# Sliding-window weights turned by VectorE and DMA instead of TensorE, and multiplied with V one body later

**Profiler page.** One profiled execution on the slowest core, in us unless ns is written; L12 is line 12 of the kernel. 1 busy time (PEld: TensorE's weight loads), 2 busy tenths in 40 slices (PEclk: granted clock), 3 DMA queues, 4 the chain that ended last, 5 costly groups with the idle time before them and its releaser, 6 DMA issues. The chain is left out here.

```text
span 2113.0 us, 30619 instructions
## 1 busy us (share of the span) xinstructions
PE 2103.0 (100%) x9926; PEld 1757.0 (83%) x9926; DVE 1434.4 (68%) x2688; ACT 964.9 (46%) x1855; POOL 191.5 (9%) x197
## 2 busy tenths in 40 slices
PE   9999999999999999999999999999999999999999
PEld 7888888888888888888888888888888888888887
DVE  6677777777633578888888733677777676769432
ACT  6444444445423445555555533544454545446221
POOL 0101111113011010000000112200000000003000
PEclk9999999999999999999999999999999999999999
DMA  7334434346635523333223734532434334345742
GB/s 231 95 86 115 111 109 109 109 110 194 180 81 138 152 80 89 89 89 88 85 83 84 229 108 119 165 107 75 121 93 130 85 101 115 102 114 154 212 116 69
DMA packets 393778, 249.55 MB, mean 118 GB/s; under 512 B 15104, under 2 KB 366592, under 8 KB 393728
## 3 DMA queue, kind: packets, MB, share of 16 engines
q1 hardware_dynamic: 384992, 241.17, 40.1%
q10 hardware_dynamic: 8736, 7.74, 1.4%
HBM read 210.33 MB, written 24.12 MB: 111 GB/s over the span
## 5 line engine op out<-in xcount | busy, mean ns | idle before, releaser
L637 PE MATMUL pp<-act_hi,w_hi 128*128 128x512 f32 x2304 | 904.1, 392 | 3.4 <-DVE w_lo L611 1.3
L639 PE MATMUL pp<-act_hi,w_lo 128*128 128x512 f32 x2304 | 897.9, 390 | 0.0
L638 PE MATMUL pp<-act_lo,w_hi 128*128 128x512 f32 x2304 | 897.8, 390 | 0.0
L611 DVE TENSOR_TENSOR w_lo<-raw,w_hi 128x512 fp32r<-128x512 f32 x680 | 454.9, 703 | 319.6 <-ACT w_hi L603 319.3
L603 ACT ACTIVATE w_hi<-raw 128x512 fp32r<-128x512 f32 (+1 forms) x684 | 394.4, 624 | 454.4 <-PE pp L639 235.3
L637 PEld LDWEIGHTS pp<-act_hi,w_hi 128*128 128x128 f32 x2304 | 432.9, 188 | 93.4 <-issue 2.5
L639 PEld LDWEIGHTS pp<-act_hi,w_lo 128*128 128x128 f32 x2304 | 432.5, 188 | 91.2
L638 PEld LDWEIGHTS pp<-act_lo,w_hi 128*128 128x128 f32 x2304 | 433.0, 188 | 85.8 <-issue 0.2
L1983 ACT ACTIVATE s_prob<-ps,s_minus 128x256 f32<-128x256 f32 x96 | 44.6, 470 | 105.0 <-DVE s_minus L2062 97.8
L656 POOL TENSOR_TENSOR pT_lo<-gathered,pT_hi 128x640 fp32r<-128x640 f32 x30 | 46.5, 1570 | 358.8 <-ACT pT_hi L652 358.8
L1305 ACT ACTIVATE prob<-ps,minus,q_scale 128x512 f32<-128x512 f32 (+1 forms) x64 | 39.0, 615 | 78.3 <-DVE minus L1385 78.3
(11 more groups left out here) (422 smaller groups left out, 2794.8 us busy)
## 6 DMA issues: line engine op xcount, KB each, us to landing
raw<-w_in SPq DMA_DIRECT2D x48, 1024.0 KB, 5.9
raw<-swa_w_in SPq DMA_DIRECT2D x36, 1024.0 KB, 5.6
raw<-mla_w_in SPq DMA_DIRECT2D x23, 1024.0 KB, 5.8
raw<-mla_w_out SPq DMA_DIRECT2D x16, 1024.0 KB, 6.5
raw<-swa_w_out SPq DMA_DIRECT2D x16, 1024.0 KB, 6.2
raw<-w_out SPq DMA_DIRECT2D x16, 1024.0 KB, 7.0
x_feature_major<-xT SPq DMA_DIRECT2D x8, 1024.0 KB, 9.8
y_whole<-y_feature_major SPq DMA_DIRECT2D x7, 1024.0 KB, 6.7
```

Source lines behind the costliest of these rows:

```text
L611: q.eng.tensor_tensor(dst, raw_piece(tile, p), high, ALU.subtract).then_inc(s_lo, tile.ups(p))
L637: q.eng.matmul(psum[:, :], wh, ah, start=start and n == 0, stop=False)
L638: q.eng.matmul(psum[:, :], wh, al, start=False, stop=False)
L639: last = q.eng.matmul(psum[:, :], wl, ah, start=False, stop=stop and n == PIECE // P - 1)
```

**Timings so far.**

| | before |
|---|---|
| median of 3 runs | 2114.38 us |
| profiled execution: its time / its span | 2114.82 / 2113.0 us |
| TensorE matmul (PE) busy | 2103.0 us, 100% |
| VectorE (DVE) busy | 1434.4 us, 68% |
| ScalarE (ACT) busy | 964.9 us, 46% |
| GpSimd (POOL) busy | 191.5 us, 9% |
| granted TensorE clock | full in all 40 slices |

**Computes.**

```python
def swa_sink_attention(q, k, v, sinks):      # q (1, 512, 32, 64), k, v (1, 512, 4, 64)
    qb = q.reshape(B, nb, BLOCK, SWA_KV_HEADS, SWA_GROUP, D)   # nb = 4 blocks of 128 queries
    kw, vw = band(k), band(v)                # the block before and the block itself: 256 keys
    s = jnp.einsum('bnqhgd,bnkhd->bnhgqk', qb, kw) * (D ** -0.5)
    s = jnp.where(valid, s, NEG_INF)         # causal, window of 128
    m = jnp.maximum(jnp.max(s, axis=-1, keepdims=True), sink)
    e = jnp.exp(s - m)
    p = e / (jnp.sum(e, axis=-1, keepdims=True) + jnp.exp(sink - m))
    return jnp.einsum('bnhgqk,bnkhd->bnqhgd', p, vw).reshape(B, S, 2048)

def swa_layer(x, ...):                       # D_MODEL 2048, S 512
    proj = rmsnorm(x, g) @ w_in              # 2048 x 4608: q, k, v, gate
    q, k = rope(q), rope(k)                  # first 16 of 64 dimensions
    return x + (swa_sink_attention(q, k, v, sinks) * silu(gate)) @ w_out

x = x + mla_layer(x)                         # 16 heads, dense causal
x = rmsnorm(swa_layer(x), final_norm)
out = x + stick_and_lru_layer(x)             # 8 heads of stick-breaking attention, 8 LRU blocks
```

**Modification.** In bodies 1 to 15, the loop's attention bodies, TensorE no longer transposes the weights. VectorE transposes their 32x32 blocks into `turned`, 1,792 columns for a pair, and 16 DMAs from SyncE's queue put the quarters in their places in `gathered`. ScalarE copies the high part from there at the end of the body; GpSimd makes the low part in the next body, where the product with V now stands (`pv_prev`), behind the four pieces of the query. The normalisation moves from VectorE to ScalarE, and the factor 0.5 that it held goes into the multiplication by the gate. The keys of a pair are copied a body earlier, and all scores of a pair stand together at the head of the body. The loop is entered at body 2, with body 1 written out. Body 16 keeps TensorE's transposes for its own pair and does two products with V; the first pieces of out2 around it, and the loads of its y, are put in another order (not shown).

```diff
+PAIR_SLOTS = 2 * 7 * Q32
...
+                if phase == "mla":
+                    gather_dmas(q, SLOTS, SYNC_BANDS)
+                else:
+                    if not (isinstance(i, int) and i == 1):
+                        q.eng.wait_ge(*q.at("G.low_parts", body=i, phase="swa"))
+                    gather_dmas(q, PAIR_SLOTS, range(QUADS))
...
+                    if k == 0 and turned:
                         gather(i - 1)
                 if store:
-                    store_y(q, phase, i - 1, i - 2)
-            unit(0, False)
-            unit(1, False)
+                    store_y(q, phase, i - 1, i - (2 if phase == "mla" else 3))
...
+        def turn_pair(q, h):
+
+            rows = turned[:, :].rearrange("p (g n) -> p g n", g=QUADS)
+            for block, slot, n in ((0, 0, 1), (2, 1, 6)):
+                at = (7 * h + slot) * Q32
+                out_ = rows[:, :, at:at + n * Q32].rearrange("p g (b n) -> p b g n", n=Q32)
+                in_ = s_prob[:, h, block * P:(block + n) * P].rearrange("p (b g n) -> p b g n", g=QUADS, n=Q32)
+                m = q.eng.transpose(out_, in_)
+            return m
...
             def scores(h, half):
                 if attn:
-                    if h == 1 and (not isinstance(i, int) or i >= 2):
-                        q.eng.wait_ge(*q.at(f"V.y_sum{half}1", i - 1))
...
             def turn(h):
 
-                if attn:
-                    q.eng.wait_ge(*q.at(f"V.norm{h}"))
+                if not proj:
+                    if h == 0:
+                        q.eng.wait_ge(*q.at("V.y_prev"))
+                    q.eng.wait_ge(*q.at(f"A.norm{h}"))
...
+            def pv_prev():
+
+                if not attn or (isinstance(i, int) and i == 1):
+                    return
+                q.eng.wait_ge(*q.at("G.low_parts" if proj else "V.lo_prev"))
+                q.eng.wait_ge(*q.at("G.pair", i - 1))
+                for half, parts in enumerate((((0, 0, 0, 2), (1, 2, 1, 1)), ((2, 4, 0, 2), (1, 3, 0, 1), (3, 6, 1, 1)))):
+                    bank = PAIR_BANK[half]
+                    for n, (j, at, to, blocks) in enumerate(parts):
+                        both = pair[:, j, :, :].rearrange("p d n -> p (d n)")
+                        q.eng.matmul(pair_tokens(bank[:, :], to, blocks), both, pair_slots(s_pT_hi, at, blocks),
+                                     start=n == 0, stop=False, skip_group_check=True)
+                        m = q.eng.matmul(pair_tokens(bank[0:HD2, :], to, blocks), pair[:, j, 0, :], pair_slots(s_pT_lo, at, blocks),
+                                         start=False, stop=n == len(parts) - 1, skip_group_check=True)
+                    m.then_inc(*q.did(f"pv_prev{half}", rest=half == 1 and proj))
...
             def pv():
 
-                if attn:
+                if not proj:
...
-                q.eng.wait_ge(*q.at("G.keys", i))
+                q.eng.wait_ge(*q.at("G.keys", i - 1))
             scores(0, 0)
             scores(0, 1)
             scores(1, 0)
+            scores(1, 1)
             if attn:
                 piece(q_tile, 0, pp[0])
-                if not proj:
-                    early_output(q, 2, 0, 1)
-                scores(1, 1)
                 piece(q_tile, 1, pp[0])
             piece(q_tile, 2, pp[0])
-            piece(q_tile, 3, pp[0])
-            if not proj:
+            if not proj:
+                early_output(q, 2, 0, 1)
                 q.eng.wait_ge(*q.at("V.gate"))
                 early_output(q, 2, 1, 3)
+            piece(q_tile, 3, pp[0])
+            pv_prev()
+            if not proj:
+                early_output(q, 2, 3, 4)
+                early_output(q, 2, 4, 5, range(0, 2))
             turn(0)
             if not proj:
-                early_output(q, 2, 3, 4)
+                early_output(q, 2, 4, 5, range(2, 4))
...
+            def normalise(h):
+
+                if attn:
+                    q.eng.wait_ge(*q.at(f"V.inv{h}"))
+                    for b in range(NB):
+                        pr = s_prob[:, h, b * 2 * P:(b + 1) * 2 * P]
+                        m = q.eng.activation(pr, pr, ACT.Identity, scale=s_inv[:, h, b:b + 1])
+                    m.then_inc(*q.did(f"norm{h}"))
+
+            def low_prev(half):
+
+                if attn and (not isinstance(i, int) or i >= 2):
+                    q.eng.wait_ge(*q.at(f"T.pv_prev{half}"))
+                    q.eng.activation(s_y_low[0:HD2, half, :], PAIR_BANK[half][HD2:P, :], ACT.Copy).then_inc(*q.did(f"low_prev{half}"))
+
+            def gathered_hi():
+                if attn and proj:
+                    for half in range(2):
+                        q.eng.wait_ge(s_turned[half], lin(8 * QUADS * QUADS * (H1 - 1), 8 * QUADS * QUADS, i))
+                    copy_hi(q, s_pT_hi[:, :], gathered[:, :], "turned_hi", rest=True)
...
+            normalise(0)
             this_hi(0)
+            normalise(1)
...
-            def normalise(h):
+            def inverse(h):
                 if attn:
                     q.eng.wait_ge(*q.at(f"A.sink{h}"))
                     q.eng.tensor_tensor(s_total[:, h, :], s_total[:, h, :], s_sinkexp[:, h, :], ALU.add).then_inc(*q.did(f"sum{h}"))
                     q.eng.wait_ge(*q.at(f"V.sum{h}"))
                     q.eng.reciprocal(s_inv[:, h, :], s_total[:, h, :]).then_inc(*q.did(f"inv{h}"))
-                    q.eng.wait_ge(*q.at(f"V.inv{h}"))
-                    for b in range(NB):
-                        pr = s_prob[:, h, b * 2 * P:(b + 1) * 2 * P]
-                        m = q.eng.tensor_scalar(pr, pr, s_inv[:, h, b:b + 1], 0.5, ALU.mult, ALU.mult)
-                    m.then_inc(*q.did(f"norm{h}"))
...
+            prev = attn and (not isinstance(i, int) or i >= 2)
             maxima(0, 0)
             maxima(0, 1)
             maxima(1, 0)
-            normalise(0)
+            maxima(1, 1)
+            inverse(0)
+            if not proj:
+                q.eng.wait_ge(*q.at("A.turned_hi", i - 1))
+                sub_lo(q, s_pT_lo[:, :], gathered[:, :], s_pT_hi[:, :], "lo_prev")
+            inverse(1)
             first_lo(1)
-            this_lo(0)
+            if not proj:
+                y_lo(q, 2, range(8, 12))
+            first_lo(2)
+            if attn and proj:
+                for h in range(2):
+                    q.eng.wait_ge(*q.at(f"A.norm{h}"))
+                    m = turn_pair(q, h)
+                    if h == 0:
+                        this_lo(0)
+                m.then_inc(*q.did("turned"))
...
+            if prev:
+                sum_prev(0)
+                sum_prev(1)
+                if proj:
+                    q.eng.wait_ge(s_ystore, lin(16 * (H1 - 2), 16, i))
+                q.eng.wait_ge(*q.at("V.sum_prev11"))
+                q.eng.scalar_tensor_tensor(s_y[:, 0, :] if proj else y_whole[:, KC - 2, :], s_y_sum[:, :], 0.5, s_y[:, 1, :],
+                                           ALU.mult, ALU.mult).then_inc(*q.did("y_prev"))
+                q.eng.wait_ge(*q.at("V.y_prev"))
...
+            if prev and proj:
+                q.eng.wait_ge(*q.at("A.turned_hi", i - 1))
+                sub_lo(q, s_pT_lo[:, :], gathered[:, :], s_pT_hi[:, :], "low_parts")
+            if proj:
+                if attn:
+                    q.eng.wait_ge(*q.at("T.s11"))
+                else:
+                    q.eng.wait_ge(*q.at("V.v_lo1", phase="kv", body=0))
+                for dst, src in ((pairk_hi, s_k_hi), (pairk_lo, s_k_lo)):
+                    m = q.eng.tensor_copy(dst[:, :], src[:, bass.ds(i // PAIRS_PER_KV, 1), :].bitcast(F32).rearrange("p o s -> p (o s)"))
+                m.then_inc(*q.did("keys"))
```

More of the change, by code:

```diff
@@ L139 @@
     "swa": {
[L140 to L146, removed]
+        "T": "s00 s01 s10 s11 pv_prev0 pv_prev1 t00 t01 t10 t11 pv0 pv1".split(),
+        "A": ("exp00 exp01 exp02 exp03 sink0 exp10 exp11 exp12 exp13 sink1 norm0 norm1 tanh low_prev0 low_prev1 pt_hi00 "
+              "pt_hi01 pt_hi10 pt_hi11 q_hi0 q_hi1 turned_hi y_low0 y_low1").split(),
+        "V": ("gate ready0 minus00 minus01 ready1 minus10 minus11 sum0 inv0 lo_prev sum1 inv1 turned q_cos q_turn q_sin qr "
+              "q_lo0 q_lo1 sum_prev00 sum_prev01 sum_prev10 sum_prev11 y_prev silu pt_lo00 pt_lo01 pt_lo10 pt_lo11 "
+              "y_sum00 y_sum01 y_sum10 y_sum11 y").split(),
+        "G": "sink low_parts keys pair".split(),
     },
@@ L727, in store_y @@
         def store_y(q, phase, body, tile_at):
-            q.eng.wait_ge(*q.at("V.y", body=body, phase=phase))
+            q.eng.wait_ge(*q.at("V.y" if phase == "mla" else "V.y_prev", body=body, phase=phase))
             q.eng.dma_start(y_dram[tile_at], (y_out if phase == "mla" else s_y)[:, 0, :]).then_inc(s_ystore, 16)
@@ L734, in load_y @@
             attention, units, last = BEFORE[n]
-            stores = sum(BEFORE[m][1] - 1 for m in range(1, n + 1)) - (1 if n < 3 and part < 3 else 0)
+            stores = sum(BEFORE[m][1] - 1 for m in range(1, n)) + (4 * part + 4 if n < 3 and part < 3 else units - 1)
```

(202 more changed lines are left out.)

27 lines of the change are left out of this document (6 added, 21 removed).

**Effect.** Slower: a run takes 2.1% more time than it did.

The kernel after takes 2158.73 us (median of 4 runs, 2158.09 to 2159.84), the kernel before in the same comparison 2114.7 us: the ratio is 1.0208, with a 95% interval of 1.0195 to 1.0221. The change costs 44 us. The prediction was 2093 us.

The account below looks back on a forecast made before the run. TensorE, busy for all 26.00 us of a loop window, was taken to bound the stage. From 2114.4 us, 23 us of transposes came off and 2 us of waiting in body 16 went on: 2093 us, range 2088 to 2102.

Parts of the forecast that it names:

- TensorE's saving: Bodies 1 to 15: 14 transposes leave each body, 1.53 us a pair, 23 us in all.
- I expect no wait in the loop: Loop: turned weights ready 13 us into a body, gathered near its end, several us left before the product with V.
- The issue time: Gather on one queue: a DMA takes 0.595 us to issue, so 16 take about 9.5 us.
- way to the other side: Issuing delays weight load or high part; TensorE waits 2 us or more in 15 bodies; about 2122 us; slower: 0.03.
- the weak place: Body 16: late high part, low part, product with V, y and transposes hang in a row; 2 us of waiting.

**Why the prediction was wrong.**

**TensorE's saving was right.** The prediction took 14 transposes out of 15 bodies at 1.53 us a body, 23 us. With only the order of two ScalarE steps changed, an inner body took 25.39 us against 26.91 before, 1.52 us less. Up to the head of body 16 that run gained 24 us; 1.6 us of them are a product with V that moved from the loop into body 16 and were no gain.

**"I expect no wait in the loop" is the step that failed.** The prediction followed the gather (the 16 DMAs that put the turned weights in their places) only to the product with V, which stands halfway into the next body, and there it did have time: with the two steps swapped GpSimd's low part ended 8.9 us before the product. Its forecast left out what else stands behind the gather in the same queues. ScalarE made the fourth high piece of the next tile only behind the gathered high part; VectorE had the gate, the maxima and the turn of the next pair behind that piece. That turn starts the next gather, so the steps ran in a ring of 29.15 us: 11.6 us to issue and land 16 DMAs, 2.25 us of ScalarE, 4.12 us for one low piece, 11.16 us of attention. TensorE needs 25.4 us, so it waited: 15 bodies of 28.95 instead of 25.41 us on average lost 53 us, which turned a gain of 24 into a loss of 29 by the head of the last body. This is the main cause, and it is shown: swapping the two ScalarE steps, with everything else as in the change, took the kernel from 2158.73 to 2105.73 us. Four more DMAs per pair cost 25.3 us while the ring stood (2184.03 us), and nothing with the steps swapped (2105.06 us).

**The prediction put nothing for GpSimd's low part holding VectorE up, and the ring needed that too.** Its operation of 4.04 us began 0.5 us ahead of a VectorE piece that reads two operands in SBUF (`raw` and `w_hi`), and that piece took 4.12 us instead of 0.69. Those 3.4 us are nearly the whole excess of the ring over TensorE's 25.4 us: with only the low part moved to VectorE the kernel took 2110.37 us, 48 of the 53 us less. So either edit alone takes nearly all of the loss away, and the two losses don't add up; with both the kernel took 2106.38 us. The Trainium skill, "SBUF — State Buffer", section "SBUF: two separate sides", describes a port pair that VectorE and GpSimd share as an exclusive lock: against a GpSimd operation that reads SBUF, a VectorE operation with two SBUF inputs is blocked for the whole instruction if GpSimd started first. By that rule the piece runs only when GpSimd's operation ends, and the trace agrees: GpSimd's row ends at 887.19 us, the piece at 887.74, 0.55 us later. The same GpSimd operation beside the gate and the maxima, which read PSUM (what TensorE wrote), cost nothing (0.69 and 0.55 us as ever).

**The issue time was read rightly, its place wrongly.** The prediction put 16 DMAs at 9.5 us; they took 10.03 us. Its way to the other side, a late weight load or high part that holds back ScalarE and VectorE, with 2 us or more of waiting per body, was near the mechanism that came, at 3.5 us a body; it was given as 2122 us, and a slower kernel a chance of 0.03. What it lacked is the way back to the gather, by which the steps add up to a period. The Trainium skill, "DMA: Bandwidth & Descriptors", section "Issuing engines are not separate DMA queues", says that issuing from several engines saves only the sequencer's time, usually small beside the transfer. Here it isn't small: 10.03 us to issue, 2.0 us for one to land.

**The last body was sized at 2 us of waiting and cost about 14.** With the two ScalarE steps swapped the kernel took 2105.73 us, where 2114.7 less TensorE's 23 us is 2091.7; 13.1 us of the difference arise from the head of that body on, the moved product with V left out. The prediction named that body as the weak place and its chain of engines, but not its loads. A load of y took 16.42 us beside the last gather and other loads, and ScalarE waited 6.2 us for it with the last pair's exps and normalisation behind. Moving the high parts of these chunks of y behind the exps gave 5.5 us back (2105.73 to 2100.19 us). What the rest consists of, beyond a wait of 4.6 us for the late chunks, no run shows.

**What to carry to other kernels.**

When a result crosses into the next iteration, follow it through every in-order queue and not only to its consumer: list what stands behind the step that waits for it, and see whether that leads back to the step that made it. If it does, the sum around the ring is a lower bound on the period, however idle the engines look (here VectorE was busy 67% of the kernel and ScalarE 46%). Put what feeds the busiest engine ahead of the wait; here one swapped pair of steps was worth 53 us. When several links of a ring look guilty, shortening one of them can be enough: what counts is whether the sum falls below what the busiest engine needs.

**What the runs showed of the hardware.**

The clock fell where TensorE had waited, and in the loop that cost nothing. After waits of 2.00 us and 3.53 us alike the steps of the 512-column matmuls are 0.23 us at first; in the body whose gate tile begins at 868.27 us they become 0.43 us for a few matmuls (869.77 to 872.76 us), the lower of the two levels (1.2 GHz). The length of the last wait alone didn't decide it: 2.00 us stood ahead of this body, 1.91 us ahead of the next, which ran at full clock. Windows of the two bodies (PE, PEld, DVE, ACT and POOL busy, then the granted clock):

```profile
868.30:881.00 12.70, 12.70 (x50) 10.37 (x51) 11.80 (x21) 6.35 (x12) 0.00 (x0) 0.87 0.29 72
897.40:910.00 12.60, 12.58 (x61) 10.62 (x62) 11.65 (x21) 6.40 (x12) 0.00 (x0) 1.00 0.29 73
```

The body at 0.87 is followed by a wait of 1.91 us, the body at full clock by one of 3.53 us, and both last 29.15 to 29.19 us: the slow matmuls only used up time that TensorE would have waited. So the waits of the page, 38.6 us for low pieces, understate the 53 us that the ring cost. From body 16 on the lower clock may have cost time, as it was 0.85 in the 35 us from 1150 us with the two ScalarE steps swapped; no run kept that apart.

VectorE's low piece that GpSimd's operation held up appears in the profile as a long busy one, not as idle time before it, so VectorE's busy total (1434.4 before, 1435.1 after) hid that it stood still for 3.4 us a body. And the time to issue a DMA isn't one number: 16 from SBUF to SBUF took 10.03 us, 0.63 each, while four from SBUF to DRAM of the same 56 KB took 1.72 us, 0.43 each. These are two cases; what makes the difference no run kept apart.
